# Pipelining the RMSNorm statistics of one token tile with the scale-and-shift of another, in an eight-core encoder trunk

**Profile.** The page is one execution under the profiler, slowest core; times in us unless marked ns, Lnnn a source line. Parts: engine busy times, 40 slices in busy tenths (PEclk is TensorE's granted clock), DMA queues, the critical chain, the costliest instruction groups (busy, mean ns, idle before and its releaser), DMA issues.

```text
span 5838.5 us, 53009 instructions; the slowest of 8 cores (5739.0 to 5838.5 us)
## 1 busy us (share of the span) xinstructions
PE 3532.1 (60%) x13813; PEld 1624.3 (28%) x13813; DVE 3267.2 (56%) x5316; ACT 2341.1 (40%) x3725; POOL 565.7 (10%) x1031
## 2 busy tenths in 40 slices
PE   8544454545334799798952333333332779979896
PEld 8422222222112244343420110100010334434343
DVE  0258787887452144466646878889544133445555
ACT  0245555564553521212135565556454431221212
POOL 0022010100000032100002120200000012210000
PEclk9765565556666799899975555556666878889897
DMA  4300000100102288643400000000101167754341
GB/s 152 87 23 27 22 28 22 31 22 26 18 11 48 52 76 103 74 73 58 73 13 0 1 0 0 4 0 0 33 7 23 36 82 93 68 67 68 55 68 58
DMA packets 344595, 248.81 MB, mean 43 GB/s; under 512 B 256424, under 2 KB 303088, under 8 KB 342256
## 3 DMA queue, kind: packets, MB, share of 16 engines
q0 software_dynamic: 295520, 142.37, 19.7%
q1 hardware_dynamic: 48784, 103.04, 5.4%
HBM read 362.55 MB, written 25.17 MB: 66 GB/s over the span
## 4 chain that ended last, share of the span: by engine, by line
PE 43%; DVE 29%; ACT 16%; issue 7%; DMA 4%; POOL 0%; DVEq 0%; ACTq 0%; SPq 0%; POOLq 0%
PE ps L231 42%; ACT arena L244 12%; DVE arena L247 12%; DVE arena L267 10%; DVE arena L256 5%; ACT arena L260 2%; DVE arena L270 2%; ACT L244 1%; DMA arena<-wout 1%; PE ps L234 1%; DMA arena<-win 1%; DMA yscr<-arena 1%; DMA arena<-x 0%; DMA arena<-wbr 0%; DVEq L130 0%
## 5 line engine op out<-in xcount | busy, mean ns | idle before, releaser
L231 PE MATMUL ps<-arena 128*128 128x512 bf16 (+2 forms) x13424 | 3446.8, 416 | 2182.4 <-DVE arena L247 1071.4
L231 PEld LDWEIGHTS ps<-arena 128*128 128x128 bf16 (+1 forms) x13424 | 1550.4, 131 | 4061.0 <-issue 3213.8
L244 ACT ACTIVATE arena<-arena 128x512 f32<-128x512 f32 (+3 forms) x1652 | 1207.1, 765 | 562.5 <-DVE arena L256 486.8
L247 DVE TENSOR_TENSOR arena<-arena 128x512 bf16<-128x512 bf16 (+5 forms) x2904 | 1236.5, 477 | 341.2 <-ACT arena L244 285.7
L256 DVE SCALAR_TENSOR_TENSOR arena<-ps,arena 128x512 f32<-128x512 f32 (+1 forms) x832 | 606.2, 732 | 474.4 <-ACT arena L244 278.8
L267 DVE TENSOR_TENSOR_SCAN arena<-arena 128x512 bf16<-128x512 f32 (+1 forms) x528 | 691.4, 1350 | 2.5
L256 DVE SCALAR_TENSOR_TENSOR arena<-arena 128x512 f32<-128x512 f32 (+3 forms) x542 | 416.4, 787 | 421.1 <-ACT arena L244 410.8
L244 ACT ACTIVATE arena<-ps,arena 128x512 f32<-128x512 f32 (+1 forms) x476 | 324.9, 688 | 798.3 <-PE ps L231 701.8
L260 ACT ACTIVATE arena<-ps 128x512 bf16<-128x512 f32 (+1 forms) x672 | 364.6, 588 | 615.6 <-PE ps L234 356.8
L244 ACT ACTIVATE arena<-ps 128x512 f32<-128x512 f32 (+2 forms) x353 | 210.3, 596 | 777.5 <-PE ps L231 769.7
L247 DVE TENSOR_TENSOR arena<-arena,ps 128x512 f32<-128x512 f32 x256 | 176.1, 688 | 426.1 <-ACT arena L244 282.4
(11 more groups left out here) (22 smaller groups left out, 239.8 us busy)
## 6 DMA issues: line engine op xcount, KB each, us to landing
arena<-wff POOLq DMA_DIRECT2D x64, 1024.0 KB, 8.5
arena<-wgate POOLq DMA_DIRECT2D x128, 256.0 KB, 4.6
arena<-adaw SPq DMA_DIRECT2D x16, 1536.0 KB, 7.8
arena<-adaw SPq DMA_DIRECT2D x32, 768.0 KB, 4.2
arena<-yscr SPq DMA_DIRECT2D x16, 1024.0 KB, 10.1
arena<-wbr POOLq DMA_DIRECT2D x128, 128.0 KB, 4.5
yscr<-arena SPq DMA_DIRECT2D x96, 128.0 KB, 1.8
arena<-x SPq DMA_DIRECT2D x16, 512.0 KB, 3.5
```

Source lines behind the costliest of these rows:

```text
L231: return S.op("pe", lambda e: e.matmul(out, lhsT=lhsT, rhs=rhs, start=start, stop=stop), R, W, inc)
L244: return S.op("act", lambda e: e.activation(out=out, in_=in_, func=func, **kw), R, W)
L247: return S.op(eng, lambda e: e.tensor_tensor(out=out, in0=a, in1=b, op=op), R, W)
```

**Starting point.**

| | before |
|---|---|
| median of the timed runs | 5911.8 us |
| profiled execution, its own time | 5840.0 us |
| its span (slowest core; cores 5739.0 to 5838.5 us) | 5838.5 us |
| PE busy | 3532.1 us (60%) |
| DVE (VectorE) busy | 3267.2 us (56%) |
| ACT (ScalarE) busy | 2341.1 us (40%) |
| mean granted TensorE clock by core | 0.726 to 0.739 |
| chain that ended last | PE 43%, DVE 29%, ACT 16%, issue 7%, DMA 4% |

**Reference program.**

```python
def rmsnorm(x, g):
    r = lax.rsqrt(jnp.mean(x * x, axis=-1, keepdims=True) + EPS)
    return x * r * g

for l in range(DEPTH):                      # DEPTH = 2, x is (8, 2048, 1024) f32
    mod = silu(c) @ ada_w[l] + ada_b[l]     # six vectors of 1024
    sh1, sc1, g1, sh2, sc2, g2 = split(mod)
    h = rmsnorm(x, norm1_g[l]) * (1.0 + sc1) + sh1
    z = h @ w_in[l]                         # feeds four mixers: pooling, SSM, RG-LRU, gMLP
    ...                                     # mixers, each projected to 1024 channels
    gates = sigmoid(h @ w_gate[l] + b_gate[l])
    x = x + g1 * (sum_k gates_k * proj_k) @ w_out[l]
    h2 = rmsnorm(x, norm2_g[l]) * (1.0 + sc2) + sh2
    x = x + g2 * (square(relu(h2 @ w_ff1[l])) @ w_ff2[l])
return rmsnorm(x, final_g)
```

**Modification.** The loop over tiles is cut into three pieces: `stats_a` (Square and ones-matmuls), `stats_b` (Sqrt and reciprocal) and `apply`. Their order becomes stats_a(i+1), apply(i), stats_b(i+1). The buffers for the squares and for the reciprocal root become two each, and the temporaries of the apply become four. Of the eight bias additions of a tile, the four of odd chunks move from ScalarE to VectorE.

```diff
-            sq = A.bf16(8 * 512).rearrange("p (c t) -> p c t", c=8)
-            rt = A.f32(512)
-            tmp = A.f32(512)
+            sq = [A.bf16(8 * 512).rearrange("p (c t) -> p c t", c=8) for _ in range(2)]
+            rt = [A.f32(512) for _ in range(2)]
+            tmps = [A.f32(512) for _ in range(3)] + [tmp2]
             shc = 0 if which == 0 else 24
-            for tt in tts:
...
+            def stats_a(i):
...
+                ACT(sq[b], xT[:, :, sl], AF.Square, [("x", c, tt) for c in range(8)], [("sq", b)])
                 ps, pk = PS()
                 for c in range(8):
-                    MM(ps, onesb, sq[:, c, :], c == 0, c == 7, ["sq", "onesb"], [pk], c == 7)
-                ACT(rt, ps, AF.Sqrt, [pk, "epsc"], ["rt"], bias=epsc[:, 0:1], scale=1.0 / D)
-                RECIP(rt, rt, ["rt"], ["rt"])
+                    MM(ps, onesb, sq[b][:, c, :], c == 0, c == 7, [("sq", b), "onesb"], [pk], c == 7)
+                pend[i] = (ps, pk)
+
+            def stats_b(i):
+                b = i % 2
+                ps, pk = pend.pop(i)
+                ACT(rt[b], ps, AF.Sqrt, [pk, "epsc"], [("rt", b)], bias=epsc[:, 0:1], scale=1.0 / D)
+                RECIP(rt[b], rt[b], [("rt", b)], [("rt", b)])
+
+            def apply(i):
...
                 for c in range(8):
-                    tm = tmp if c % 2 == 0 else tmp2
-                    STT("dve" if c % 2 == 0 else "pool", tm, xT[:, c, sl], modA[l][:, which * 8 + c:which * 8 + c + 1], rt, ALU.mult, ALU.mult,
-                        [("x", c, tt), "rt", ("modA", l)], [("tmp", c % 2)])
-                    ACT(hT[:, c, sl] if hT.shape[2] == L else hT[:, c, (tt % 2) * 512:(tt % 2 + 1) * 512], tm, AF.Identity,
-                        [("tmp", c % 2), ("mod", l)], [(hkey, c, tt)], bias=modt[l][:, shc + c:shc + c + 1])
+                    tm = tmps[c % 4]
+                    tk = ("tmp", c % 4)
+                    STT("dve", tm, xT[:, c, sl], modA[l][:, which * 8 + c:which * 8 + c + 1], rt[b], ALU.mult, ALU.mult,
+                        [("x", c, tt), ("rt", b), ("modA", l)], [tk])
...
+                    if c % 2 == 0:
+                        ACT(dst, tm, AF.Identity, [tk, ("mod", l)], [(hkey, c, tt)], bias=shcol)
+                    else:
+                        TS("dve", dst, tm, shcol, None, ALU.add, None, [tk, ("mod", l)], [(hkey, c, tt)])
+
+            stats_a(0)
+            stats_b(0)
+            for i in range(len(tts)):
+                if i + 1 < len(tts):
+                    stats_a(i + 1)
+                apply(i)
+                if i + 1 < len(tts):
+                    stats_b(i + 1)
```

More of the change, by code:

```diff
@@ L369, in rms_mod @@
             A.push()
-            sq = A.bf16(8 * 512).rearrange("p (c t) -> p c t", c=8)
-            rt = A.f32(512)
-            tmp = A.f32(512)
+            sq = [A.bf16(8 * 512).rearrange("p (c t) -> p c t", c=8) for _ in range(2)]
+            rt = [A.f32(512) for _ in range(2)]
+            tmps = [A.f32(512) for _ in range(3)] + [tmp2]
             shc = 0 if which == 0 else 24
-            for tt in tts:
+            tts = list(tts)
+            pend = {}
+            def stats_a(i):
+                tt = tts[i]
+                b = i % 2
@@ L375, in rms_mod @@
                 sl = slice(tt * 512, (tt + 1) * 512)
-                ACT(sq, xT[:, :, sl], AF.Square, [("x", c, tt) for c in range(8)], ["sq"])
+                ACT(sq[b], xT[:, :, sl], AF.Square, [("x", c, tt) for c in range(8)], [("sq", b)])
                 ps, pk = PS()
                 for c in range(8):
-                    MM(ps, onesb, sq[:, c, :], c == 0, c == 7, ["sq", "onesb"], [pk], c == 7)
-                ACT(rt, ps, AF.Sqrt, [pk, "epsc"], ["rt"], bias=epsc[:, 0:1], scale=1.0 / D)
@@ new lines, in stats_a @@
+                pend[i] = (ps, pk)
+            def stats_b(i):
+                b = i % 2
+                ps, pk = pend.pop(i)
+                ACT(rt[b], ps, AF.Sqrt, [pk, "epsc"], [("rt", b)], bias=epsc[:, 0:1], scale=1.0 / D)
+                RECIP(rt[b], rt[b], [("rt", b)], [("rt", b)])
+            def apply(i):
+                tt = tts[i]
+                b = i % 2
+                sl = slice(tt * 512, (tt + 1) * 512)
+                for c in range(8):
+                    tm = tmps[c % 4]
+                    tk = ("tmp", c % 4)
+                    STT("dve", tm, xT[:, c, sl], modA[l][:, which * 8 + c:which * 8 + c + 1], rt[b], ALU.mult, ALU.mult,
+                        [("x", c, tt), ("rt", b), ("modA", l)], [tk])
+                    dst = hT[:, c, sl] if hT.shape[2] == L else hT[:, c, (tt % 2) * 512:(tt % 2 + 1) * 512]
+                    shcol = modt[l][:, shc + c:shc + c + 1]
+                    if c % 2 == 0:
+                        ACT(dst, tm, AF.Identity, [tk, ("mod", l)], [(hkey, c, tt)], bias=shcol)
+                    else:
+                        TS("dve", dst, tm, shcol, None, ALU.add, None, [tk, ("mod", l)], [(hkey, c, tt)])
```

**Predicted.** The prediction took a serial chain of stages per tile in rms_mod as the bound: 16 tiles saving 7.0 us each, 112 us, less about 1 us for each of 8 first tiles, net about 104 of 5912, gave 5808 us, range 5765 to 5860.

**After the run.** Change in run time: -2.3%.

| | before | after |
|---|---|---|
| median of all runs | 5898.8 us (10 runs) | 5670.4 us (11 runs) |
| lowest and highest run | 5769.3, 5947.5 us | 5648.2, 5989.5 us |
| ratio, disturbed runs left out | | 0.9765, interval 0.9698 to 0.9831 |
| profiled execution: time, span | 5840.0, 5838.5 us | 5655.7, 5653.8 us |
| spans of the 8 cores | 5739.0 to 5838.5 us | 5625.7 to 5653.8 us |

In some runs a part of the cores is granted a lower TensorE clock for a part of the time; the medians over all runs hold such runs, and the ratio leaves the worst of them out.

A forecast was written before the change was run, and what follows sets the result against it.

The forecast's parts named there:

- a serial chain bounds the norm calls: In rms_mod, one tile's stages follow one another with a period of 18.8 us; no engine is the bound and TensorE waits.
- VectorE is the bound of a steady tile: After the change, VectorE's list per tile: reciprocal 3.4 us, eight STT 5.7, four bias additions 1.4 to 2.8; ScalarE needs 7.1.
- a period of 11.8 us: Steady tile after the change, including about 0.9 us of handoffs and exposed Sqrt: 11.4 to 12.8 us, taken as 11.8.
- 16 of 24 tiles profit: Norm-call tiles with a predecessor in their call save 7.0 us each, 112 us; the 8 first tiles overlap nothing.
- The sum: Net saving in the norm calls, after the first tiles' loss: about 104 us of 5912, 1.8%.
- the longer last apply: In the 8 norm calls, the first tiles lose about 1 us each in a longer apply.
- the base: Time of the whole kernel before the change, 5912 us, against which the net saving of about 104 us was set.
- the long matmul stretches untouched: The matrix stretches behind the norm calls were claimed to be untouched by the change.
- The strongest way to the other side: Denser schedule lowers TensorE clock in long matmul stretches by more than is saved, additions dear: 5935 us; slower by over 2%: 0.03.
- dear additions on VectorE: Four bias additions per tile in the apply, bounded at 0.35 to 0.69 us each, 1.4 to 2.8 us together.

**Why the prediction was right in its mechanism and wrong in its time.**

**The main cause.** The kernel is faster because each tile's Square and ones-matmuls no longer stand in line with its reciprocal and apply, so that the tile period in the norm calls falls from 18.8 to 11.45 us; this is worth 114 to 117 us. The medians of all runs fell by 228 us, from 5898.8 to 5670.4 us: the other 111 to 114 us are there because the runs of the kernel before met a lowered TensorE clock more (its median lay 133 us above its lowest run, that of the changed kernel 22 us). With the new order alone, and the bias additions left on ScalarE, the fastest core fell from 5740.2 to 5600.8 us, 139.4 us less. With the move of the bias additions alone, and the old order, it rose to 5748.6 us. Both together gave 5625.0 us. The new order is the gain, and the move takes about 24 us of it back. The kernel with the new order also has four temporaries where the old one has two, and with them a tile's apply, from the start of its reciprocal to its last output, takes 9.66 us and not 10.7. An estimate of their share is 24 tiles x 1.04 = 25 us of the 139; no run has the new order with two temporaries.

The saving lies where the norm calls lie. On core 0, whose clock was undisturbed in both profiles, the first tile of the first call and the first tile of the final norm, which was not changed, start their reciprocals at (before, then after):

```profile
233.22 3.35 DVE L270 RECIPROCAL arena<-arena 128x512 f32<-128x512 f32 x1 [11.19 <-ACT arena L244]
5653.64 3.35 DVE L270 RECIPROCAL arena<-arena 128x512 f32<-128x512 f32 x1 [8.75 <-ACT arena L244]
233.05 3.35 DVE L270 RECIPROCAL arena<-arena 128x512 f32<-128x512 f32 x1 [11.17 <-ACT arena L244]
5539.49 3.35 DVE L270 RECIPROCAL arena<-arena 128x512 f32<-128x512 f32 x1 [8.75 <-ACT arena L244]
```

That is 114.0 us less between them. From the first reciprocal of one call to that of the next, the four calls with four tiles and the work behind them shrank by 19.4, 27.2, 21.3 and 20.8 us, the four calls with two tiles by 5.7, 6.7, 6.6 and 6.3 us. Three shorter periods less a longer last apply make 21.5 us, one makes 6.8; only the 27.2 us stand out, and why is not known.

**The path was read rightly.** The prediction held that a serial chain bounds the norm calls and that TensorE waits for all of it; that after the change VectorE is the bound of a steady tile, with a period of 11.8 us; and that 16 of 24 tiles profit. The trace after shows the period at 11.44 us, with VectorE idle for 0.24 us before the reciprocal.

**The sum was a little low.** It gave 104 us. Worked out again with measured terms: the period fell by 18.8 - 11.45 = 7.35 us, times 16 tiles is 118 us. A call's last apply, from the start of its reciprocal to its last output, grew from 10.7 to 11.2 us, not by 1 us; times 8 calls that takes 4 us. The result is 114 us. Cores at equal clock differ by 115.2 us, and by 113.9 us between the two profiles (core 0, 5745.4 and 5631.5 us). The mis-sized terms are the period (0.35 us a tile, 6 us in all) and the longer last apply (4 us).

**The step that failed is the base.** The prediction subtracted its 104 us from 5912 us, a median of two runs, and called the long matmul stretches untouched. But that base stood 146 us above the lowest run of the kernel before, 5765.6 us, because some cores had a lowered TensorE clock. The lowest run of the changed kernel took 5648.2 us and its median 5670.4 us, 22 us above it. So of the miss of 5808 - 5670 = 138 us, 124 us are what the lowered clock added to the base and not to the runs after. The remaining 13 us are the saving itself: the lowest runs differ by 117 us, where the sum had 104. Taken from the undisturbed cores of the profile before (up to 5766.3 us), the same 104 us would have given 5662 us; the forecast's range ended at 5765, where the undisturbed kernel before stood. The profile before showed this. Its slowest core, core 3, was 99.5 us longer than core 6. Busy time of the two cores below in one stretch of the second MLP (length, PE, PEld, DVE, ACT, POOL, granted clock, DMA share, GB/s), of the kernel before:

```profile
core 0: us, PE busy (x) PEld busy (x) DVE busy (x) ACT busy (x) POOL busy (x), PEclk, DMA share, GB/s
5170.00:5640.00 470.00, 444.76 (x2020) 198.23 (x2019) 291.23 (x395) 94.08 (x146) 22.98 (x28) 0.97 0.39 63
...
core 3: us, PE busy (x) PEld busy (x) DVE busy (x) ACT busy (x) POOL busy (x), PEclk, DMA share, GB/s
5170.00:5640.00 470.00, 416.97 (x1694) 175.39 (x1693) 258.92 (x343) 102.19 (x145) 23.78 (x29) 0.86 0.41 66
```

Core 0 issued 2020 matmuls in these 470 us at a clock of 0.97, core 3 1694 at 0.86. A part of that difference is place and not clock: core 3 ran behind, and its stretch holds the reciprocals of two norm calls (at 5188.4 and 5465.3 us), that of core 0 of one. Up to the last call with four tiles the two cores were level, at 4160.1 and 4163.0 us; from there to the final norm core 0 took 1493.5 us and core 3 1584.6. The chain that ended last tells the same: in this stretch a run of 125 matmuls took 27.15 us on core 0 and 29.85 us on core 3, which in the first layer had also taken 27.15. In the profile after, all such runs of its slowest core took 27.15 or 27.16 us. A lowered clock comes and goes in launches of one and the same kernel, from 5765.6 to 6117.7 us for the kernel before, so it needs no change to appear. Whether the changed kernel meets it less often is not settled, and so it stays open how much of the 124 us is the change's doing: 9 of 18 of its runs lay within 10 us of its lowest against 6 of 35 for the kernel before, but only 2 of 8 for the kernel with the new order and all biases on ScalarE.

**The strongest way to the other side did not come.** It wanted a lower clock in the long stretches because of the denser schedule, and dear additions on VectorE. The additions took 0.49 us each. The granted clock was 1.00 in a stretch of MLP matmuls of the changed kernel (893 in 195 us), as it was on core 0 before (886 in 195 us, from 5196 us). Disturbed runs of the changed kernel reached 5989.5 us, but the kernel before reached 6117.7.

**What the prediction did not ask.** It took the move of four bias additions as a given part of the new period, and never priced the period without it. Without the move ScalarE runs eight activations in 5.36 us, beside eight STT in 5.39 us, and the period is 10.34 us, 1.1 us shorter. The Trainium skill, "Perfetto Trace Analysis", in its section on optimizing Scalar/DVE operations, says that an operation is faster on VectorE where a performance mode serves it, but that work may be better off on ScalarE if VectorE is saturated. The runs bear out both halves: the addition takes 0.49 us on VectorE against 0.67 to 0.72 on ScalarE, and yet the kernel is 24 us slower with half of the additions there, because VectorE also holds the 3.35 us reciprocal and the eight STT, while ScalarE's Square hides under that reciprocal.

**What to carry to other kernels.**

Before moving work between engines, write down each engine's list for one period of the pipelined loop, and put the work on the engine that has slack in that list; an operation that is shorter on the bound engine still lengthens the period. Give a saving in microseconds from the chain's period and check it on cores at equal granted clock. Before subtracting it from a median, look at the spans and clocks of all cores: where they differ by about as much as the saving (99.5 us here, against 104 forecast), the base itself is uncertain by that much, and the range has to say so.

**What the runs showed of the hardware that was not expected.**

The granted TensorE clock differed between cores that run one program in one launch, from 0.713 to 0.736, and spans with it, from 5744.6 to 5881.0 us. Over 17 launches of the kernel before the slowest core took 5765.6 to 6117.7 us, three times the gain under study.

A VectorE addition of a per-partition scalar, 128x512 from f32 to bf16, took 486 ns, where a two-input STT of the same size took 717 ns and a reciprocal 3353 ns: one reciprocal takes as long as seven additions, about the time of ScalarE's Square (3.60 us) that now runs beside it.
